# Matmuls whose result is not read, placed behind light score pieces of a three-branch attention decoder

### What does this kernel compute?

```python
for l in range(DEPTH):                     # 2 layers, x is (8, 2048, 1024)
    h = rms_norm(x, norm_pre[l])
    a_q, a_k, a_v, a_z, b_q, b_kv, b_kr, b_z, c_q, c_k, c_v, c_z, g = split(h @ w_in[l])
    oa = diff_attention(a_q, a_k, a_v, lam, rel_bias)      # 4 heads x 2 maps, full causal
    oa = rms_norm(oa, da_subln[l]) * (1.0 - lam_init)
    ob = mla_attention(q_nope, q_rope, k_nope, k_rope, v)  # 8 heads, full causal, from latents
    oc = sliding_window_attention(c_q, c_k, c_v, sinks, rel_bias)   # 8 heads, window 128
    y = g0 * ((oa * silu(a_z)) @ w_br_a) + g1 * ((ob * silu(b_z)) @ w_br_b) + g2 * ((oc * silu(c_z)) @ w_br_c)
    x = x + rms_norm(y @ w_out[l], norm_post[l])
    x = x + sigmoid(x @ w_ple_gate[l]) * (p[l] @ w_ple_proj[l])
```

### What was edited?

Before the program is built, `idle_fill` estimates TensorE's columns behind each score piece, against a plan of 0.62 of a nominal time of the job's pair. Where work is short it puts 1 to 3 matmuls of 512 columns behind the piece: 225 in a layer, 31 of them in head 3 of branch a, 171 in heads 0 to 6 of branch b, 23 in the last heads of branch c. They read `hT`, write the projection bank that the next unit will use, and their result is not read. Before them TensorE waits until the previous unit in that bank has been copied out.

```diff
+UNIT_WORK = {"aq": 4096, "ak": 4096, "ck": 4096, "cq": 4096, "av": 4096, "cv": 4096, "az": 4096, "bz": 4096, "cz": 4096,
+             "lat": 3328, "kv": 4096, "bq": 768, "bk": 512, "bv": 512}
+PAIR_TIME = {"a": 7.6, "b": 3.9, "c": 5.2}
+
+def idle_fill():
+    out = {}
+    left = 0.0
+    for n, (st, hd, s) in enumerate(JOBS):
+        ps = pieces(JOBS[n])
+        mine = sum(w + 90 for _, _, w in ps)
+        both = sum(w + 90 for j in (n - n % 2, n - n % 2 + 1) for _, _, w in pieces(JOBS[j]))
+        plan = 0.62 * 2400 * PAIR_TIME[st] * mine / both
+        work = sum(UNIT_WORK[u[0]] for p in range(len(ps)) for u in AFTER[(n, p)])
+        if st == "c":
+            work += 4 * 512 + 512
+        else:
+            i = tile_of(st, s)
+            work += sum(w for _, _, w in ps) * (0.5 if st == "a" else 0.75) + (1024 if st == "a" else 128)
+        for j in range(max(0, n - 6), n):
+            jst, jhd, js = JOBS[j]
+            if j + LAG[jst] == n:
+                work += {"a": 256, "b": 64}[jst] * (tile_of(jst, js) + 1) if jst != "c" else 512
+        left = max(-1024.0, left + plan - work)
+        k = max(0, int(left // 512))
+        left -= 512 * k
+        for p in range(len(ps)):
+            out[(n, p)] = k * (p + 1) // len(ps) - k * p // len(ps)
+    return out
+
+WARM = idle_fill()
...
         piece_no = [0]
+        unit_no = [0]
 
         def project(u):
 
             pos = UPOS[u]
+            unit_no[0] = pos + 1
...
+        def warm(k):
+            b = 6 + unit_no[0] % 2
+            pe.wait_ge(s_ev.h, s_ev.at(l, ALLU[min(unit_no[0], len(ALLU)) - 2]))
+            for _ in range(k):
+                pe.matmul(PS(b), hT[:, 0, 0:128], hT[:, 0, 0:512], start=True, stop=True)
...
                     for u in AFTER[(n, p)]:
                         project(u)
+                    if WARM[(n, p)]:
+                        warm(WARM[(n, p)])
```

### What did one profiled run look like?

One profiled execution on the slowest core, in us unless ns is written; L12 is line 12 of the kernel. 1 busy time (PEld: TensorE's weight loads), 2 busy tenths in 40 slices (PEclk: granted clock), 3 DMA queues, 4 the chain that ended last, 5 costly groups with the idle time before them and its releaser, 6 DMA issues.

```text
span 2644.4 us, 50788 instructions; the slowest of 8 cores (2608.2 to 2644.4 us)
## 1 busy us (share of the span) xinstructions
PE 2196.8 (83%) x15114; PEld 1154.5 (44%) x15114; DVE 1343.8 (51%) x3010; ACT 1350.3 (51%) x2942; POOL 1081.3 (41%) x1930
## 2 busy tenths in 40 slices
PE   0699998867769879998877999977777787999898
PEld 0245555535446334443333555545445532444343
DVE  2334666556764552223562566664777356222255
ACT  3145776667766632222443567665777565222243
POOL 3114544445244014553671545435444510455343
PEclk9877998878789889999998999877978898999999
DMA  9735888678997965672864687885998696477244
GB/s 215 112 61 95 142 129 131 122 129 147 172 154 102 160 100 52 69 76 82 176 174 68 95 133 125 139 147 98 148 169 149 128 154 125 37 77 80 63 139 141
DMA packets 970948, 318.52 MB, mean 120 GB/s; under 512 B 925580, under 2 KB 954680, under 8 KB 970296
## 3 DMA queue, kind: packets, MB, share of 16 engines
q1 hardware_dynamic: 828432, 264.52, 52.3%
q0 software_dynamic: 140672, 49.16, 18.3%
q10 hardware_dynamic: 1576, 1.59, 0.3%
HBM read 137.81 MB, written 25.18 MB: 62 GB/s over the span
## 4 chain that ended last, share of the span: by engine, by line
PE 59%; SPq 11%; issue 7%; DMA 7%; DVE 6%; POOL 6%; ACT 4%; POOLq 0%; DVEq 0%; ACTq 0%
PE ps L596 13%; PE ps L670 7%; PE ps L603 6%; SPq L1618 6%; DMA arena<-arena 6%; PE ps L760 6%; PE ps L791 5%; PE ps L683 4%; PE ps L642 3%; PE ps L615 3%; DVE arena L1072 3%; PE ps L764 3%; PE ps L676 2%; PE ps L739 2%; PE ps L690 2%
## 5 line engine op out<-in xcount | busy, mean ns | idle before, releaser
L1072 DVE TENSOR_SCALAR_CACHE_REDUCE arena<-ps 128x1024 f32<-128x1024 f32 (+7 forms) x512 | 497.6, 988 | 441.5 <-PE ps L764 224.0
L760 PE MATMUL ps<-arena 96*128 96x512 bf16 (+7 forms) x1280 | 395.6, 385 | 140.0 <-DVE arena L1072 134.1
L924 ACT ACTIVATE arena<-arena 128x1152 bf16<-128x1152 f32 (+15 forms) x256 | 306.3, 1197 | 146.8 <-DMA arena<-arena 84.9
L596 PE MATMUL ps<-arena 128*128 128x512 bf16 x1536 | 366.4, 382 | 14.7 <-SPq L568 14.7
L918 ACT ACTIVATE arena<-arena 128x1152 bf16<-128x1152 f32 (+15 forms) x256 | 306.0, 1197 | 107.9 <-DVE arena L1072 103.1
L1251 DVE SCALAR_TENSOR_TENSOR arena<-arena,ps 128x512 f32<-128x512 f32 x192 | 131.9, 687 | 385.0 <-ACT arena L975 381.9
L975 ACT ACTIVATE arena<-ps 128x512 f32<-128x512 f32 x192 | 114.7, 597 | 415.7 <-PE ps L603 415.7
L1072 DVE TENSOR_SCALAR_CACHE_REDUCE arena<-ps,arena 128x128 f32<-128x128 f32 (+7 forms) x256 | 208.1, 816 | 139.2 <-PE ps L764 65.5
L1400 POOL TENSOR_TENSOR arena<-arena 128x512 f32<-128x512 f32 x96 | 121.9, 1270 | 318.2 <-ACT arena L863 318.1
L596 PEld LDWEIGHTS ps<-arena 128*128 128x128 bf16 x1536 | 150.9, 98 | 198.1 <-issue 19.1
L683 PE MATMUL ps<-arena 128*128 128x256 bf16 x1536 | 201.4, 290 | 43.2 <-DMA arena<-w_in 22.2
(11 more groups left out here) (186 smaller groups left out, 3622.8 us busy)
## 6 DMA issues: line engine op xcount, KB each, us to landing
arena<-w_in POOLq DMA_DIRECT2D x68, 256.0 KB, 7.2
arena<-x SPq DMA_DIRECT2D x32, 512.0 KB, 10.7
arena<-arena SPq DMA_TRANSPOSE x716, 3.7
x_scr<-arena SPq DMA_DIRECT2D x16, 512.0 KB, 3.1
arena<-x_scr SPq DMA_DIRECT2D x16, 512.0 KB, 4.3
out<-arena SPq DMA_DIRECT2D x16, 512.0 KB, 3.1
u_scr<-arena SPq DMA_DIRECT2D x14, 512.0 KB, 3.7
arena<-u_scr SPq DMA_DIRECT2D x14, 512.0 KB, 7.4
```

Source lines behind the costliest of these rows:

```text
L596: pe.matmul(PS(pg), WG[wb][:, kc, br, :], hT[:, kc, tb * 512:(tb + 1) * 512], start=kc == 0, stop=kc == 7)
L760: mm = pe.matmul(ps[:, 0:b - a], q, kr[hd % 2][p0:p0 + K, a:b], start=True, stop=True)
L924: act.activation(out=PB[slot4(n)][:, 0:N], in_=SB[s_slots(n)[0]][:, 0:N], func=AF.Exp, scale=-1.0, bias=mn[:, 4 * (n % 4) + last:4 * (n % ...
L1072: dve.tensor_scalar(out=buf[:, c0:c0 + w], in0=PSP((pair + 2 * p) % 4)[:, 0:w], scalar1=0.0, scalar2=start, op0=ALU.add, op1=ALU.min, accu ...
```

### How fast was the old version?

| | before |
|---|---|
| median of 3 runs | 2632.37 us |
| the profiled execution's own time | 2646.02 us |
| its span (slowest core) | 2644.4 us |
| spans of the 8 cores | 2608.2 to 2644.4 us |
| granted clock of the 8 cores | 0.904 to 0.919 |
| TensorE busy, slowest core | 2196.8 us (83%), 15114 matmuls |
| VectorE busy | 1343.8 us (51%) |
| ScalarE busy | 1350.3 us (51%) |
| GpSimd busy | 1081.3 us (41%) |
| chain that ended last | TensorE 59%, SyncE's queue 11%, DMA 7%, VectorE 6% |

### Did it help?

New time over old: 1.0069, so slower.

The changed kernel took 2650.93 us, the median of its runs, against 2632.33 us before, now the median of four runs: a ratio of 1.0069, with a 95% interval of 1.0049 to 1.0089, or 18 us slower. The forecast was 2620 us.

What follows compares the result with a forecast made beforehand. The prediction took no single engine to bound the stretch changed. Added matmuls on the path, 36 us, less 48 us returned by the clock, gave -12 us: 2620 us, with a range of 2590 to 2656 us.

Steps and rivals of the forecast that it cites:

- a third of the matmuls' 108 us on the path: Cost term: 450 added matmuls take 108 us of TensorE time, of which 36 us was put on the path.
- 48 us given back by the clock: Gain term: a higher TensorE clock saves 74 us in both layers, of which 65%, 48 us, was counted.
- the way to be slower: Transposes and VectorE keep the pace, fills delay ready score pieces: half of 108 us against 20 us, 2666 us; slower: 0.33.
- 0.24 us: Price of one added matmul of 512 columns at the full clock, from sixteen of 256 columns in 1.91 us.
- from 0.83 to 0.95: Assumed rise of TensorE's mean clock in the 400 us, making 293 busy us into 256 us.
- 74 us less: TensorE's existing work at the higher clock: 37 us less in a layer, 74 us in both.
- 65% of it: Share of the clock's 74 us counted as time saved, 48 us; where transposes limit, it buys nothing.
- limited by transposes: Stretches where transposes issued one behind another, 1.37 us for one, set the pace and a higher clock buys nothing.
- room where fills are free: Waits of 0.4 to 0.7 us for VectorE behind light score pieces, where a matmul or two was free.

### Why was the prediction wrong?

**The main cause.** The change made the kernel 18 us slower (ratio 1.0069, 1.0049 to 1.0089) because its added matmuls, the fills, wait for ScalarE's copy of the last projection but one and start only behind it. In 26 of the 157 places with fills in a layer that copy stands in ScalarE's fixed order directly behind the exponentials of the previous job. TensorE then stands still until they are made and issues no scores ahead. With only these 26 places a layer, 44 of the 225 matmuls, the kernel was already 15 us slower (1.0057, 1.0043 to 1.0072). Without them, the other 181 matmuls left it at 2632.3 and 2632.9 us.

**The step that failed: a sum without the wait.** The forecast had two terms, a third of the matmuls' 108 us on the path and 48 us given back by the clock, -12 us together. The wait for a projection's copy stood only in the sentence on the way to be slower, without a price of its own. Yet the diff shows the wait, and the old order tells why it is new: a projection waits for the copy of the projection two before it, a fill behind that projection for the copy of the one directly before it, which may just have been issued. The waits alone, without a matmul, cost 9 us (1.0033, 1.0020 to 1.0047). With the fills moved ahead of the projections and the late wait kept behind them, the loss was the same 9 us (1.0035, 1.0004 to 1.0065). The rest of the 18 us came when the fills stood behind the wait: they start when TensorE is already late, and the next score piece stands behind them. That last reading fits the timeline, where VectorE stood idle for 2.75 us behind one such wait, and the times of heads 1, 3 and 5 of branch b: 11.7 us over the kernel before with the waits alone, 10.6 us with the fills ahead and the late wait kept, 17.3 us in the changed kernel. How much it is, 9 us, is less sure, a difference of two ratios whose intervals (1.0004 to 1.0065, 1.0049 to 1.0089) overlap.

The PSUM page of the Trainium skill ("PSUM — Partial Sum Buffer", section "PSUM bank collisions raise a hardware error") says that two engines may not use one bank and partition quadrant at a time, whatever columns they touch. No run here shows a collision. By that rule a matmul whose result is not read needs its bank as much as any other, and so also the wait.

**The fills' own time and the clock: the net was small, as forecast, but not a gain.** A fill was put at 0.24 us; in the trace the second of two in a row started 0.217 us after the first (median), so 450 of them are 98 us and not 108. The page "TensorE: Matmul & The Clock Gate" of the Trainium skill, section "Back-to-back issue gap", gives columns over 2.4 plus 2.5 ns for a matmul by itself at the full clock, 216 ns for 512 columns, and about 131 ns in a sustained stream; the 217 ns here agree with the first, and with a weight load for each fill the second was not reached. With the same 450 matmuls ahead of the projections the time was that of before (0.9995, 0.9981 to 1.0008: between 5 us less and 2 us more), where -12 us was forecast. The fills are not free everywhere: in one profiled execution of each kernel, without the fills and the wait in those 26 places a layer, heads 0, 2, 4 and 6 of branch b took 8.5 us more than before and heads 1, 3 and 5 took 4.8 us less; with branch b's fills in a bank that ScalarE does not hold, heads 0, 2, 4 and 6 took 8.3 us more. Why those heads pay was not tried.

**How far the clock rises.** In four windows of 100 us in branch b the mean clock was to rise from 0.83 to 0.95, by 0.12. On the slowest core it rose to 0.865; as a mean of the eight cores it rose from 0.82 to 0.88, half as far as assumed. Over the whole span it was 0.904 to 0.919 by core before, and 0.936 to 0.942 now. All other work of TensorE was to take 74 us less. As a mean of the six cores whose traces hold every matmul, its busy time rose by 38 us; less the 98 us of the fills, the rest took 60 us less. With the fills left out of the trace, the busy time of the rest fell from 2184.3 to 2136.7 us, by 48 us. Either way the clock gave back less than the 74 us. Busy time saved was also not time saved. The forecast counted 65% of it on the path; with the fills ahead of the projections the kernel gained nothing measurable over before, so what came back covered the fills and no more. Which part was limited by transposes, as the forecast assumed, was not tried by itself.

**The wait for VectorE.** The forecast took the stalls of score pieces behind VectorE as room where fills are free. They did fall, from 134.1 to 74.7 us, but 75.6 us of waits for ScalarE's copies took their place. This was no gain of room but a move to a worse wait: the old one ends when VectorE has read a bank pair, the new one when ScalarE has gone through exponentials that themselves wait for VectorE and for transposes.

**The way to be slower** named the fills with their wait in front of ready score pieces. The wait and the place of the fills were the right mechanism, and its chance was put at 0.33. But its 2666 us was made of the fills' own time and a small return of the clock; in this sum, too, the wait had no price.

### What carries over to other kernels?

An instruction that only fills idle time must not bring a wait that is newer than the one its engine would have next anyway; look in the other engine's order for what stands ahead of the awaited instruction. Put such matmuls where their bank is already free: with the same 450 matmuls the kernel lost 18 us when they stood behind the projections and nothing measurable when they stood ahead of them. A rise of the mean clock, here from about 0.91 to 0.94, is no gain in time by itself; in every kernel here that kept it, the best result was the time of before.

### What did the runs show of the hardware?

The granted clock can rise on all cores while the kernel gets slower: 0.936 to 0.942 at 1.0069 times the time. The clock followed the matmuls more than the waits: 0.91 with the waits alone, 0.92 with 44 matmuls a layer, 0.936 with 181, and 0.938 to 0.941 with all 225, wherever the wait stood (means of the eight cores of a profiled execution).
